# A six-layer transformer on one core: last unit by column halves, merged orders in the hybrid layers, head scaling on GpSimd

**Profiler page.** How to read it: one execution, slowest core, us unless ns; L and a number is a source line. 1 busy time by engine, 2 the same in 40 slices (tenths; PEclk the granted TensorE clock), 3 DMA queues, 4 the chain that set the end, 5 groups by cost and what they waited for, 6 DMA issues and landing times. The chain is left out here.

```text
span 2547.0 us, 33681 instructions
## 1 busy us (share of the span) xinstructions
PE 2487.2 (98%) x13451; PEld 2096.5 (82%) x13451; DVE 1718.7 (67%) x1924; ACT 1439.3 (57%) x1603; POOL 53.3 (2%) x62
## 2 busy tenths in 40 slices
PE   8999999999999999999999999999999999999998
PEld 6889978787888888888777789878898788887887
DVE  5565466788888898888975754566556665557654
ACT  5344354488788788888855444454443544445442
POOL 0000010000000000000000000000000000000000
PEclk9999999999999999999999999999999999999999
DMA  8255552499999999999955255452655255542552
GB/s 301 67 182 199 183 202 69 164 362 343 339 340 347 329 349 346 335 348 336 347 188 196 79 207 184 167 186 85 207 188 183 67 198 189 183 173 80 194 182 99
DMA packets 241908, 555.49 MB, mean 218 GB/s; under 512 B 10761, under 2 KB 36769, under 8 KB 241441
## 3 DMA queue, kind: packets, MB, share of 16 engines
q1 hardware_dynamic: 241696, 552.40, 62.1%
HBM read 551.29 MB, written 1.07 MB: 217 GB/s over the span
## 5 line engine op out<-in xcount | busy, mean ns | idle before, releaser
L1810 DVE TENSOR_TENSOR wlo<-raw,whi 128x2048 fp32r<-128x2048 f32 x488 | 1118.3, 2299 | 480.5 <-ACT whi L1441 478.7
L1441 ACT ACTIVATE whi<-raw 128x2048 fp32r<-128x2048 f32 x488 | 935.6, 1923 | 580.3 <-issue 143.2
L919 PE MATMUL bank<-xt_hi,whi 128*128 128x256 f32 x1056 | 298.9, 283 | 0.0
L919 PE MATMUL bank<-xt_hi,wlo 128*128 128x256 f32 x1056 | 298.7, 283 | 0.0
L919 PE MATMUL bank<-xt_lo,whi 128*128 128x256 f32 x1056 | 298.7, 283 | 0.0
L762 PE MATMUL bank<-whi,xt_hi 128*128 128x512 f32 (+1 forms) x528 | 204.2, 387 | 6.9 <-DVE wlo L1816 3.6
L919 PEld LDWEIGHTS bank<-xt_lo,whi 128*128 128x128 f32 x1056 | 202.4, 192 | 1.4
L919 PEld LDWEIGHTS bank<-xt_hi,whi 128*128 128x128 f32 x1056 | 202.4, 192 | 1.3
L919 PEld LDWEIGHTS bank<-xt_hi,wlo 128*128 128x128 f32 x1056 | 202.5, 192 | 0.0
L762 PE MATMUL bank<-wlo,xt_hi 128*128 128x512 f32 (+1 forms) x528 | 197.9, 375 | 0.0
L762 PE MATMUL bank<-whi,xt_lo 128*128 128x512 f32 (+1 forms) x528 | 197.8, 375 | 0.0
(11 more groups left out here) (303 smaller groups left out, 4084.0 us busy)
## 6 DMA issues: line engine op xcount, KB each, us to landing
raw<-in_moe_wg SPq DMA_DIRECT2D x88, 1024.0 KB, 5.8
raw<-in_moe_wu SPq DMA_DIRECT2D x88, 1024.0 KB, 5.7
raw<-in_moe_wd SPq DMA_DIRECT2D x88, 1024.0 KB, 5.5
raw<-in_mlp_w_up SPq DMA_DIRECT2D x64, 1024.0 KB, 5.3
raw<-in_mlp_w_down SPq DMA_DIRECT2D x64, 1024.0 KB, 4.8
raw<-in_diff_w_in SPq DMA_DIRECT2D x24, 1024.0 KB, 5.3
raw<-in_w_in SPq DMA_DIRECT2D x19, 1024.0 KB, 8.1
raw<-in_moba_w_in SPq DMA_DIRECT2D x12, 1024.0 KB, 5.1
```

Of the source, the lines that this page charges most:

```text
L919: mm = pe.matmul(bank[b + f // 2][:, f % 2 * S:(f % 2 + 1) * S], w[:, k, f * P:(f + 1) * P], a[:, kx, :], start=(kx == 0 and i == 0 and f ...
L1441: act.activation(whi[u % NH][:, :], raw[u % NR][:, :], ACT.Copy).then_inc(hi_ready[u % NR], 2)
L1810: dve.tensor_tensor(wlo[u % NR][:, :], raw[u % NR][:, :], whi[u % NH][:, :].bitcast(F32), ALU.subtract).then_inc(lo_ready[u % NR], 2)
```

**Timings so far.**

| | before |
|---|---|
| median of 3 runs | 2552.73 us (2552.05 to 2553.04) |
| the profiled execution | 2548.83 us, its span 2547.0 us |
| TensorE matmul busy | 2487.2 us (98%) |
| VectorE busy | 1718.7 us (67%) |
| ScalarE busy | 1439.3 us (57%) |
| GpSimd busy | 53.3 us (2%) |
| granted TensorE clock | 0.998 |

**Task.**

```python
# hybrid mixer: three parts, each normalised, then projected
y = concatenate([rms_normalise(y_pool), rms_normalise(y_chunk), rms_normalise(y_sb)]) * g_mix
m = y @ w_out
# differential attention: 8 heads of 128 columns, each normalised by its own mean square
o = (p[:, :, 0] - lam * p[:, :, 1]) @ v
o = rms_norm(o, sub_g) * (1.0 - lambda_init)
y = o.reshape(B, S, H * DIFF_V_DIM) @ w_out
# the end of the network
h = h + sqrelu_mlp(rms_norm(h, mlp_norm_g[i]), mlp_w_up[i], mlp_w_down[i])
return rms_norm(h, final_norm_g)
```

**Patch.** The last layer's last unit is folded into tile 1 by halves of 512 columns, and each half is added, squared, scaled and stored by itself. In the differential layers the scaling of each head moves from VectorE (two instructions per head, each 128 columns of one tile) to GpSimd (two instructions per head, each 128 columns of both tiles, one for the root and one for the gain). In the hybrid layers ScalarE copies out the last piece of the second chunk ahead of the splits of that chunk's units, VectorE takes the second pair of stick scores ahead of a split, and the low part of one unit (the out-projection's last) is made after the last transposes of the mixed heads instead of among the softmax heads.

```diff
             # SyncE
-            for t in range(NT):
-                sp.wait_ge(y_done, t + 1)
-                sp.dma_start(out[0, t * P:(t + 1) * P, :], y[:, t]).then_inc(stored, 16)
-            sp.wait_ge(stored, 16 * NT)
+            sp.wait_ge(y_done, 1)
+            sp.dma_start(out[0, 0:P, :], y[:, 0]).then_inc(stored, 16)
+            for half in range(2):
+                c = slice(half * 512, (half + 1) * 512)
+                sp.wait_ge(y_done, half + 2)
+                sp.dma_start(out[0, P:2 * P, c], y[:, 1, c]).then_inc(stored, 16)
+            sp.wait_ge(stored, 16 * 3)
             # GpSimd
+            def diff_norms(l):
+
+                for h in range(8):
+                    r = done[0]
+                    roots(1)
+                    pool.wait_ge(root_ready, r + 1)
+                    v = y[:, :, h * P:(h + 1) * P]
+                    scale = rstd[:, r % 8, 0:NT].rearrange("p t -> p t ()").broadcast_to([P, NT, P])
+                    gains = subg[:, DIFF_SLOT[l]].rearrange("p c -> p () c").broadcast_to([P, NT, P])
+                    link(pool.tensor_tensor(v, v, scale, ALU.mult))
+                    ins = pool.tensor_tensor(v, v, gains, ALU.mult)
+                    ins.then_inc(normed, 1)
...
-                roots({HYB: 6, DIFF: 10}.get(KIND[l], 2))
+                if KIND[l] == DIFF:
+                    diff_norms(l)
+                roots(6 if KIND[l] == HYB else 2)
             # TensorE
-            def fold_rows(u, a_hi, a_lo, k, kk, t, begin, end):
+            def fold_rows(u, a_hi, a_lo, k, kk, t, begin, end, halves=(0, 1)):
...
-                    for half in range(2):
+                    for half in halves:
...
+                        if l == NL - 1 and t == 1 and n == len(units) - 1:
+
+                            for half in range(2):
+                                for kk in range(2):
+                                    mm = fold_rows(u, *hidden(g), 2 * (n % 2) + kk, kk, t, False, kk == 1, (half,))
+                                mm.then_inc(half_done if half == 0 else used[u % NR], 1)
+                            return
             # ScalarE
                     units = PLAN.proj[l][c]
-                    after(units[:-1])
+                    first = 0 if KIND[l] == HYB and c == 1 else len(units) - 1
+                    after(units[:first])
                     for t in range(int(c < 2), NT):
                         evacuate(l, c, t)
-                    after(units[-1:])
+                    after(units[first:])
...
+            def square_halves():
+
+                for half in range(2):
+                    c = slice(half * 512, (half + 1) * 512)
+                    act.wait_ge(x_summed, squares[0] + half + 1)
+                    act.activation(y[:, 1, c], x[:, 1, c], ACT.Square, accum_out=sq[:, 1, half:half + 1]).then_inc(
+                        squared, 1)
             # VectorE
+            def end_by_halves(acc, g):
+
+                for half in range(2):
+                    c = slice(half * 512, (half + 1) * 512)
+                    if half == 0:
+                        dve.wait_ge(half_done, 1)
+                    else:
+                        acc_ready(acc, 1)
+                    dve.tensor_tensor(x[:, 1, c], x[:, 1, c], bank[6 + half][:, :], ALU.add).then_inc(x_summed, 1)
+                dve.wait_ge(squared, squares[0] + 2)
+                link(dve.tensor_tensor(sq[:, 1, 0:1], sq[:, 1, 0:1], sq[:, 1, 1:2], ALU.add))
+                r = root(ask_root(sq[:, 1, 0:1], 1.0 / D, NORM_EPS, 1))
+                for half in range(2):
+                    c = slice(half * 512, (half + 1) * 512)
+                    dve.scalar_tensor_tensor(out=y[:, 1, c], in0=x[:, 1, c], scalar=r[:, 0:1], in1=g[:, c],
+                                             op0=ALU.mult, op1=ALU.mult).then_inc(y_done, 1)
...
-                        head_asks.append(ask_root(sq[:, :, h], 1.0 / P, NORM_EPS, 2))
-                        if h:
-                            norm_head(l, h - 1)
+                        ask_root(sq[:, :, h], 1.0 / P, NORM_EPS, 2)
...
-                    if i >= late_parts(l):
+                    if i >= late_parts(l) and kind != HYB:
                         for u, half in late_used(l, i):
                             lo(u + NH, (half,))
...
                 take_scores(0)
+                take_scores(1)
                 after(third[:1])
-                take_scores(1)
                 take_scores(2)
...
-            def norm_head(l, h):
-
-                r = root(head_asks.pop(0))
-                for t in range(NT):
-                    v = y[:, t, h * P:(h + 1) * P]
-                    ins = dve.scalar_tensor_tensor(out=v, in0=v, scalar=r[:, t:t + 1], in1=subg[:, DIFF_SLOT[l]],
-                                                   op0=ALU.mult, op1=ALU.mult)
-                ins.then_inc(normed, 1)
...
                 turn_mixed(l, 2)
-                if KIND[l] == DIFF:
-                    norm_head(l, 7)
                 turn_mixed(l, 3)
+                if KIND[l] == HYB:
+
+                    lo(PLAN.proj[l][-1][0] + NH, (0, 1))
```

More of the change, by code:

```diff
@@ L332, in build @@
         y_done, stored = sem("y_done"), sem("stored")
+        half_done = sem("half_done")
         w_in = [A["w_in"][0], A["w_in"][1], A["diff_w_in_2"][0], A["moba_w_in_2"][0], A["swa_w_in_2"][0],
@@ L1468, in norms @@
                 after(units[-2:])
-                if rms:
+                if q == 3 * NL:
+                    square_halves()
+                elif rms:
                     square()
@@ L1840, in ask_root @@
                 asked[0] += 1
+                if r >= 8:
+                    dve.wait_ge(root_ready, r - 7)
                 dve.tensor_scalar(var[:, r % 8, 0:w], src, scale, eps, ALU.mult, ALU.add).then_inc(var_ready, 1)
@@ L1936, in norms @@
                     return
+                if final:
+                    end_by_halves(acc, g)
+                    return
                 if rms:
@@ L2242, in late_norm @@
                 gain_done(1)
-            def norm_head(l, h):
-                r = root(head_asks.pop(0))
-                for t in range(NT):
-                    v = y[:, t, h * P:(h + 1) * P]
-                    ins = dve.scalar_tensor_tensor(out=v, in0=v, scalar=r[:, t:t + 1], in1=subg[:, DIFF_SLOT[l]],
-                                                   op0=ALU.mult, op1=ALU.mult)
-                ins.then_inc(normed, 1)
-            head_asks = []
             def gates_of(l):
```

**After the run.** Run time stayed within half a per cent, down by 0.46%.

| | before | changed |
|---|---|---|
| median of 5 runs | 2552.05 us (2549.97 to 2553.04) | 2539.85 us (2538.59 to 2540.95) |
| ratio | 1 | 0.9954, 95% interval 0.9942 to 0.9967 |
| the profiled execution, its span | 2548.83 us, 2547.0 us | 2538.59 us, 2536.8 us |

A forecast was written before the change was run, and what follows sets the result against it. TensorE was taken to bound the kernel, with 98% of the span. Gains of 3.6 us, 1.5 us, 3 us and about 1.2 us summed to 9.3 us, so 2543.5 us; range 2538.5 to 2549 us.

The forecast's parts named there:

- Start of the out-projection: Hybrid layers: moving a split behind the transposes cuts the 2.28 us late start; about 1.8 us per layer, 3.6 us together.
- Copy and scores reordered: Hybrid layers: second score pair ahead of a split removes a 0.95 us wait, earlier ScalarE copy one or two more; 1.5 us.
- Head scaling moved to GpSimd: Differential layers' heads: VectorE loses 0.60 us per head, so TensorE waits less; 1.5 us per layer, 3 us together.
- The forecast's way to a slower kernel: GpSimd holds VectorE up: 32 new instructions costing TensorE 0.5 us each, 16 us, ending near 2559 us; slower 0.05.
- The last head: Differential layers: the last head's scale takes GpSimd longer but starts earlier; no change.
- Tail: Behind the last matmul: first half's add overlaps matmuls, square and last store half as large, scaling stays 1.28 us; about 1.2 us.

The follow-up runs named there:

- two variants of its head scaling: Changed kernel with the heads' scaling back on VectorE, 2541.68 us; changed kernel with GpSimd scaling only 8 of each head's 128 columns, 2539.58 us.

**Why the prediction was right, and where its terms were off.**

The main cause of the measured 12.2 us is one reordering in the two hybrid layers: the split of a late weight unit no longer stands ahead of the low part of the mixed heads on VectorE. Put alone into the old kernel, it took the time from 2551.52 to 2543.84 us (ratio 0.9965, interval 0.9953 to 0.9978); undone alone in the new kernel, it brought the time from 2539.85 up to 2546.62 us. In the traces it is worth 5.4 us of the 10.2 us that they show. TensorE's wait ahead of each out-projection went from 2.28 us to 0.32 us with it: VectorE had waited 0.74 us for the unit's rounding and then split it for 1.23 us, while the mixed heads stood ready.

Point by point:

- *Start of the out-projection, forecast 1.8 us in each hybrid layer.* The mechanism held and the size nearly: 1.97 us in each. The forecast left out what came behind the wait. In both traces with the wait (the old kernel and the new one with the split put back), the granted clock was 0.62 and 0.61 over the 4 us after it in the first hybrid layer; in the four traces without it (the new kernel, two variants of its head scaling, and the old kernel with the split moved), the clock there was 1.00. That was worth another 1.5 us.
- *Copy and scores reordered, forecast 1.5 us for both hybrid layers.* It gave 1.59 us in the first and 0.36 us in the second. In the first, a wait of 1.00 us for ScalarE's copy went, with 0.37 us of it coming back at the next scores, and the scores' wait of 0.95 us for VectorE became one of 0.50 us for ScalarE's copy, which had stood hidden behind it. No run tests this part by itself. In the three other traces that have it, the first layer gained 1.8 and 2.6 us and, in an execution where a weight unit came late, lost 0.7 us.
- *Head scaling moved to GpSimd, forecast 1.5 us in each differential layer.* This is the term that was mis-sized: 0.6 us in each. The forecast saw that GpSimd could hold VectorE up, but set this aside because VectorE mostly reads the accumulator in those stretches. It does, and those reads were not held (0.42 us beside GpSimd's 0.61 us, as elsewhere). But in two of the eight heads each, two of its short instructions that read and write the on-chip memory alone were held until the GpSimd instruction ended: 0.17 us became 0.71 us, and 0.23 us became 0.59 us. The first negates the maxima for the exponentials, the second finishes the factors by which the head's output is multiplied, and both stand in the chain that TensorE waits for. With GpSimd's instructions cut to 16 of 256 columns each layer was 1.45 us shorter again. The Trainium skill's page "SBUF — State Buffer", section "Who interferes with whom", says that VectorE and GpSimd share one pair of ports, that `tensor_scalar`, which both held instructions are, can take it, and that the first to issue then has the pair for its whole instruction while the other waits. The trace agrees, as the VectorE instruction of 0.71 us ended 0.02 us behind GpSimd's. The forecast's way to a slower kernel, 0.5 us lost for each of the 32 new GpSimd instructions, did occur, but with 2.9 us in all, some 0.09 us each, which is less than the 4.1 us that the relief of VectorE was worth in the two layers.
- *The last head, forecast as no change.* So it was: no matmul behind the heads waits longer by more than some hundredths of a microsecond, and the lead doesn't fall there.
- *Tail, forecast 1.2 us.* Measured 1.24 us: 0.69 us up to the last scaled column and 0.55 us in the store. The square of a half took 0.63 us against 1.06 us for the whole, so it was not half as long, and the scaling took 1.42 us in place of 1.28 us; the sum came out near the forecast all the same.

The terms that the forecast named come to 3.94 + 1.95 + 1.23 + 1.24 = 8.4 us by the traces, against 9.3 us forecast, with 1.5 us of clock on top that it did not name. That the sum came so near the traces' 10.2 us is in part luck: the head scaling fell 1.8 us short, and the clock and the hybrid layers made up for it. The 10.2 us between the two profiled spans contain these and 0.3 us of a faster first load. The medians differ by 2 us more. The 17 later runs of the old kernel recorded mean granted clocks from 0.994 to 0.999, 0.996 in the middle, and spans from 2546.2 to 2555.2 us, longer where the clock was lower; the five of the new kernel recorded 0.998 and 0.999. At 0.998 the old kernel's spans average 2547.4 us (four runs) and the new kernel's 2539.0 us (two runs), 8.4 us apart; at 0.999 they are 2548.0 us (one run) and 2537.5 us (three runs), 10.5 us apart. So part of the median's gain of 12.2 us goes with the clock. Whether the missing waits alone account for the higher clock of the new kernel is not settled.

**What to carry to other kernels.**

Look for the work that stands ahead of a wait on the same engine without being needed for it: a split of 1.23 us that nobody wanted for several microseconds, with 0.74 us of waiting for its own input, cost TensorE 2 us in each of two layers, and moving it was worth more than all else in the change. Before work is moved to GpSimd to relieve VectorE, look at which short VectorE instructions will run beside it: of some 2 us per layer that the relief could give, the collisions took 1.45 us. When an engine's last steps are cut in halves, count each half by its own row; 512 columns took 0.63 us where 1024 took 1.06 us.

**What the runs showed of the hardware that was not expected.**

- TensorE's granted clock fell to its lower level behind the 2.3 us wait in the first hybrid layer in both traces that have the wait (0.62 and 0.61 over some 4 us), and not behind the equally long wait in the second hybrid layer (1.00 in both), with the same work ahead of it. In another execution it fell behind shorter waits (0.64 at 1316 to 1320 us, behind 0.67 and 1.57 us; 0.53 at 1404 to 1408 us, behind 0.71 us twice). All six traces have a low stretch in the second hybrid layer between 456 and 484 us, behind waits of less than 1 us: 0.68 in the old kernel and 0.57 in the new at 468 to 472 us. What decides where it falls, the rows don't show.
- A GpSimd multiplication of 128x256 took 0.61 us at its shortest and 1.54 us beside a VectorE split of 1.22 us that had begun 0.14 us earlier; a VectorE `tensor_scalar` of 128x2 took 0.71 us in place of 0.17 us beside a GpSimd multiplication that had begun 0.04 us earlier. In both, the one that began second waited. A reciprocal of 128x4 that began inside a GpSimd multiplication kept its 0.17 us.
